# Expert stage: the weights of a group made behind the first dot of the next group

**Trace summary.** The page is one execution under the profiler, slowest core; times in us unless marked ns, Lnnn a source line. Parts: engine busy times, 40 slices in busy tenths (PEclk is TensorE's granted clock), DMA queues, the critical chain, the costliest instruction groups (busy, mean ns, idle before and its releaser), DMA issues.

```text
span 2329.6 us, 22768 instructions
## 1 busy us (share of the span) xinstructions
PE 1783.7 (77%) x4875; PEld 813.8 (35%) x4875; DVE 1218.4 (52%) x3148; ACT 501.8 (22%) x1247; POOL 1284.4 (55%) x1302
## 2 busy tenths in 40 slices
PE   8698898878657777777777777687778778788766
PEld 1154554526233333323333333332223334343422
DVE  1112313312366655665655665566655577777763
ACT  0012212211012121221221221222222123222321
POOL 2000000000057777777777777777777777777764
PEclk9899999986679999999899999999999999999989
DMA  9910000002499999999999999999999999999997
GB/s 371 361 74 27 9 18 25 19 31 57 131 325 349 356 355 352 352 341 356 349 341 356 346 333 355 346 350 343 349 341 350 360 352 360 344 348 369 341 344 274
DMA packets 193856, 650.01 MB, mean 279 GB/s; under 512 B 22589, under 2 KB 29855, under 8 KB 192752
## 3 DMA queue, kind: packets, MB, share of 16 engines
q0 software_dynamic: 156672, 570.49, 66.8%
q1 hardware_dynamic: 36328, 76.50, 9.0%
q10 hardware_dynamic: 792, 2.32, 0.3%
HBM read 641.44 MB, written 8.25 MB: 279 GB/s over the span
## 4 chain that ended last, share of the span: by engine, by line
POOL 25%; issue 21%; DMA 12%; PE 7%; DVE 5%; POOLq 1%; ACT 1%; DVEq 0%; SPq 0%; ACTq 0%
POOL u_rows L1369 13%; DMA v_rows<-in_peer_v_dram,v_idx 12%; POOL v_rows L1369 11%; PE ps_y L1731 6%; DVE u_rows L1528 1%; DMA u_rows<-in_peer_u_dram,u_idx 1%; DVE key_scores_w L1539 1%; POOLq L54 0%; POOLq L56 0%; DVE top L1540 0%; DVE top_i L1541 0%; PE ps_r L1705 0%; DVE top_i L1542 0%; DVE top L1538 0%; PE ps_r L1722 0%
## 5 line engine op out<-in xcount | busy, mean ns | idle before, releaser
L1731 PE MATMUL ps_y<-v_rows,wt_diag 128*128 128x512 f32 x2176 | 1083.9, 627 | 414.1 <-DMA v_rows<-in_peer_v_dram,v_idx 343.8
L1528 DVE CUSTOM_DVE_ANT_0 u_rows<-u_rows,h_cur 128x1024 f32<-128x1024 f32 x544 | 648.5, 1225 | 337.5 <-DMA u_rows<-in_peer_u_dram,u_idx 329.3
L1731 PEld LDWEIGHTS ps_y<-v_rows,wt_diag 128*128 128x128 f32 x2176 | 388.9, 195 | 1035.3 <-issue 992.8
L1369 POOL DMA_INDIRECT u_rows<-in_peer_u_dram,u_idx x544 | 613.5, 1128 | 213.6 <-issue 158.5
L1369 POOL DMA_INDIRECT v_rows<-in_peer_v_dram,v_idx x544 | 602.2, 1107 | 166.6 <-issue 151.1
L421 PE MATMUL ps_z<-w_in,hT 128*128 128x512 f32 (+5 forms) x560 | 235.4, 576 | 13.5 <-DVE hT L570 13.5
L666 POOL TENSOR_TENSOR z_cc_ch<-z_cc_ch 128x256 f32<-128x256 f32 (+1 forms) x5 | 3.6, 725 | 350.5 <-DVE z_cc_ch L607 350.5
L1451 ACT ACTIVATE wt_diag<-ident,wts 128x128 f32<-128x128 f32 x544 | 166.3, 388 | 38.8 <-DVE wts L1534 37.8
L1705 PE MATMUL ps_r<-wq,hT_next 128*128 128x256 f32 (+1 forms) x640 | 149.8, 388 | 6.3 <-ACT hT_next L1431 6.3
L1446 ACT ACTIVATE act_val<-dots 128x8 f32<-128x8 f32 x68 | 14.2, 209 | 620.7 <-DVE dots L1528 620.5
L421 PEld LDWEIGHTS ps_z<-w_in,hT 128*128 128x128 f32 (+1 forms) x560 | 97.3, 178 | 130.7 <-issue 106.4
(11 more groups left out here) (345 smaller groups left out, 1309.3 us busy)
## 6 DMA issues: line engine op xcount, KB each, us to landing
ada_ring<-in_ada_w_dram SPq DMA_DIRECT2D x12, 2048.0 KB
u_rows<-in_peer_u_dram,u_idx POOLq DMA_INDIRECT x544, 6.3
v_rows<-in_peer_v_dram,v_idx POOLq DMA_INDIRECT x544, 6.2
wq<-in_peer_wq_dram SPq DMA_DIRECT2D x4, 2048.0 KB, 18.2
w_in<-in_w_in_dram SPq DMA_DIRECT2D x4, 1668.0 KB, 11.1
w_in<-in_w_in_dram SPq DMA_DIRECT2D x2, 3336.0 KB, 15.7
w_out<-in_w_out_dram SPq DMA_DIRECT2D x1, 4096.0 KB, 16.3
swa_scores<-in_x_prompt_dram SPq DMA_DIRECT2D x4, 512.0 KB
```

Of the source, the lines that this page charges most:

```text
L1369: g.indirect_dma_start(rows[:, j, :], None, table, bass.IndirectOffsetOnAxis(where[:, j:j + 1], 0))\
L1528: v.tensor_tensor_reduce(u_rows[:, j, :], u_rows[:, j, :], h_cur[:, :], 1.0, 0.0, ALU.mult, ALU.add, dots[:, par, j:j + 1]).then_inc(s["u_ ...
L1731: mm = nc.tensor.matmul(ps_y[:, c * 512:(c + 1) * 512], diag[:, par, j, :], v_rows[:, j, c * 512:(c + 1) * 512], start=(first and j == 0), ...
```

**Old kernel.**

| | before |
|---|---|
| time, median of 3 runs | 2340.77 us (2333.51 to 2342.79) |
| profiled execution | 2331.31 us, span 2329.6 us |
| PE busy | 1783.7 us, 77% |
| VectorE (DVE) busy | 1218.4 us, 52% |
| ScalarE (ACT) busy | 501.8 us, 22% |
| GpSimd (POOL) busy | 1284.4 us, 55% |
| L1528 dots, DVE, x544 | 648.5 us, 1225 ns each; idle before 337.5 us |
| L1731 sums, PE, x2176 | 1083.9 us, 627 ns each; idle before 414.1 us |
| gathers (queue q0) | 570.49 MB |

**Task.**

```python
idx = jnp.take_along_axis(cidx, sel, axis=-1)        # 16 experts per head and token
g = jax.nn.softmax(top_s, axis=-1)                   # the gates
u = u_tab[idx]
act = jax.nn.gelu(jnp.einsum('thkd,td->thk', u, xb).astype(jnp.float32))
vv = v_tab[idx]
return jnp.einsum('thk,thkd->td', (g * act).astype(vv.dtype), vv)
```

**Patch.** In `slot` the first dot of group i+1 is taken ahead of `weigh(i)`, and the other dots stay where they were. Slots that have no next dots, or that run `norm`, `begin` or the sample norm (`before`), keep the old order. The four sample groups do not pass through `slot`.

```diff
                 def slot(i, par, gates, pairs=None, keys=None, before=None, dots_next=True):
 
+                    early = 1 if dots_next and not before else 0
+                    take_dots(i + 1, 1 - par, range(0, early))
                     weigh(i, par, gates)
                     if pairs is not None:
                         route_pairs(pairs)
                     if before:
                         before()
                     if dots_next:
-                        take_dots(i + 1, 1 - par, range(0, NB // 2))
+                        take_dots(i + 1, 1 - par, range(early, NB // 2))
                     if keys is not None:
                         route_keys(keys)
                     if dots_next:
```

**Effect.** Run time went up by 1.1%.

With the change the kernel takes 2362.28 us (median of 6 runs, 2358.19 to 2374.29), against 2341.11 us (2328.55 to 2347.01) without it: ratio 1.011, 95% interval 1.0072 to 1.0148. It is slower by 1.1%, some 21 us.

What follows compares the result with a forecast made beforehand. It took DMA transfers to bound the expert stage, with no work removed; 0 to -6 us for earlier U-buffer release and 0 to +5 us for late sums gave 2340 us, range 2330 to 2349 us.

Steps and rivals of the forecast that it cites:

- the transfers set the pace: Expert stage: DMA transfers bound it; a group's gathers, 8.39 MB at 347 GB/s, take 24.2 us, whoever computes when.
- VectorE has time to spare: Expert stage: waiting for the next group's row and about 1.2 us on it use VectorE's spare 80 us per 200.
- An earlier release of a U buffer gives at most 6 us: GpSimd's gathers waited 6.0 us for a dot, so releasing one U buffer earlier gives at most that, 0.3%.
- The wait for the gelu goes and turns into a wait for a row: VectorE ahead of the weights: the 41.7 us gelu wait ends; it waits for the next group's first row instead.
- Late weights are caught up: TensorE's sums start later by a dot or little more, caught up within a few rows; V buffers are wanted a group later.
- term of 0 to +5 us: Expert stage: 0 to +5 us for sums that are late where TensorE was behind already.
- The way to the other side: Pair-routing groups, 32 of 64, start sums 1.23 us late, never regained: 39 us, 2380 us; slower by over 0.5% 0.12.

**Why the prediction was wrong.**

The prediction was 2340 us, within 0.5% of before; the kernel takes 2362.28 us, 1.1% more.

**Main cause.** GpSimd's issuing of gathers sets the pace of the expert stage, and a gather that starts while VectorE is in a dot (a dot product over 1024 elements, 1.23 us) is held up until the dot is over: 1.81 us in place of 0.94 with 1.0 us of the dot left. The change puts more gathers under dots. Their time grew by 36.2 us, of 41.0 us by which the profiled span grew, while GpSimd's idle time ahead of them grew by 1.7 us. (The two profiled executions lie further apart than the medians, 41 us for 21, so the share is to be taken from them and not the size.) Six spans against the kernel before (2329.6 us, gathers 1215.7 us) say the same:

| kernel | gathers, us | change | span, us | change |
|---|---|---|---|---|
| the change | 1251.9 | +36.2 | 2370.6 | +41.0 |
| dot moved in odd groups alone | 1248.4 | +32.7 | 2367.1 | +37.5 |
| dot moved in even groups alone | 1215.6 | -0.1 | 2339.9 | +10.3 |
| before, with only a wait for the next U row ahead of the weights | 1235.5 | +19.8 | 2356.4 | +26.8 |
| before, dots over half the elements | 1067.8 | -147.9 | 2183.1 | -146.5 |
| the change, dots over half the elements | 1078.0 | -137.7 | 2194.4 | -135.2 |

The one row that does not follow is that of the even groups: its 10.3 us are gaps between gathers, and by the medians that kernel is 4 us longer (interval 0 to 0.5%).

**The step that failed: "the transfers set the pace".** It was read from a DMA share of 0.94 to 0.96 and from 8.39 MB per group at 347 GB/s, 24.2 us, "whoever computes when". With it the sum had no term for what a dot's place in time costs a gather: it held 0 to -6 us for an earlier release of a U buffer and 0 to +5 us for late sums, and the missing term is some nine tenths of the loss (36.2 of the 41.0 us between the profiled executions). With dots over half the elements and the same bytes, the kernel took 2184.49 us in place of 2335.19 us, a group 21.96 us, and the DMA engines moved 385 GB/s. So 347 GB/s was what GpSimd asked for, not what the DMA engines could give. The agreement of 24.2 us with the measured 24.27 us was circular: the rate had been taken from the same stretch. The rows of the same stretches also had GpSimd busy for 151 and 153 of 200 us, and the prediction passed over it. Most of the rest of GpSimd's time is the 0.30 us between two gathers and the copies of indices; with a few waits it is 6.31 us of a group. Of GpSimd's idle time ahead of gathers only 48.7 us in the whole kernel was put down to TensorE or VectorE (35.5 and 13.2 us): it had mostly a list to work off.

**VectorE has time to spare.** True, and beside the point. VectorE's dots cost GpSimd time by when they run, not by how much of them there is: there are 544 of 1225 ns in both kernels.

**An earlier release of a U buffer gives at most 6 us.** Right: GpSimd's waits put down to dots went from 13.2 to 11.3 us over the kernel.

**The wait for the gelu goes and turns into a wait for a row.** Right: 41.7 us went to 4.3 us, and waits for U rows rose from 297.6 to 344.3 us.

**Late weights are caught up.** Right but for some 4 us. TensorE waited 70.6 us for diagonals in place of 41.2, and 276.4 us for V rows in place of 320.2, and GpSimd's idle time ahead of gathers hardly moved (380.2 to 381.9 us). With the dot moved in even groups alone, the weights of those groups came 1.9 us later on the mean, and the kernel took 2341.77 us against 2337.71 us. That is the size of the term of 0 to +5 us, for which the prediction had no row.

**The way to the other side.** The prediction had the loss as late sums in the groups that route pairs, 39 us if nothing is won back. The place was right: with the dot moved in those groups alone the kernel took 2361.1 us, beside 2337.71 us for the kernel before. The mechanism was not: with dots over half the elements the order is kept and the weights are still late (1.6 us in even groups and 0.9 us in odd ones), and the loss fell from 21 to 9.1 us, where late sums would have kept it.

**Why it is the odd groups.** For each of the eight dots of an even group, which run in the odd slots and behind them, this is the mean time in us by which the gathers that started under it exceeded their undisturbed 0.94 us:

| dot | 0 | 1 | 2 | 3 | 4 to 7 | sum |
|---|---|---|---|---|---|---|
| before | 0.21 | 0.13 | 0.84 | 0.22 | 1.22 | 2.62 |
| the change | 0.59 | 0.82 | 0.10 | 0.75 | 1.40 | 3.66 |
| odd groups alone | 0.46 | 0.80 | 0.07 | 0.76 | 1.31 | 3.40 |

About 1 us per even group, 32 times, is 33 us, most of what separates the two profiled executions. Of it 0.38 us is the moved dot itself, dot 0, and the rest falls on the dots behind the routing. The moved dot runs by itself and often holds a gather. GpSimd is then released at the end of that dot, the moment from which VectorE also counts: in one stretch of the changed kernel's trace, the weights and the routing take from 1300.85 to 1308.17 us, and the gathers, 1.24 us apart, come to 1308.27, just under the next dot. Before, VectorE first waited 0.51 us for the gelu, and its stack began 0.23 us after a gather had started, which left that gather alone. This reading of the phase fits the means and the traces; no run changed the phase alone, so the order of these offsets is argued. That the loss is gathers held by dots, and that it comes with the dot moved in the odd groups, is shown.

The Trainium skill, SBUF — State Buffer, section "Who interferes with whom", says that a VectorE instruction with two SBUF inputs contends with a GpSimd instruction that reads SBUF, and that the order of issue decides which of the two blocks. The trace agrees for a gather that comes second: with 1.0 us of a dot ahead of it it took 1.81 us in place of 0.94. It shows nothing held the other way: the 297 dots that began while a gather was running took 1.22 us, the others 1.23. The same section infers that a `tensor_tensor`, which has two inputs, leaves the making of descriptors alone. For these gathers, which take their row numbers from SBUF, the measurement decides: two-input dots hold them.

**What to carry to other kernels.**

A DMA share of 0.95 was no bound here, where one engine issues every transfer: add that engine's busy time and its fixed gaps first, and see whether anything but itself ever makes it wait. Where GpSimd issues gathers and VectorE runs long instructions with two inputs in SBUF, a collision cost up to 1.05 us with a VectorE instruction of 1.23 us; shortening them (1225 to 692 ns each, with half of each dot product left out) gave 6.5%, and reordering them lost 1% with no wait to be seen, since the lost time shows as busy time of GpSimd. Removing a wait of half a microsecond is not safe in such a loop, as it shifts one engine's phase against the other's; a wait added ahead of the weights, with no dot moved, cost 0.6% (2353.7 us for 2337.71).

**What the runs showed of the hardware.**

- A gather of 128 rows of 4 KB took 0.94 us of GpSimd alone, and ended about 0.8 us after the end of the VectorE instruction under which it had started (1.21 us with 0.4 us left, 1.81 us with 1.0 us left). Dots, and other products and sums with two inputs over 1024 elements, all do this: under the scaling of the norm (1.28 us, at 1339.75) a gather took 1.87 us. So do those over 256 elements, by less: with 0.34 us left of a sum of two inputs (line 1549) a gather took 1.19 us.
- Instructions with one input did not: 23 gathers that started under the sum over one-hots with 0.33 to 0.54 us of it left, 25 under index searches with 0.25 to 0.40 us left and 20 under `match_replace`, which writes its 128 or 256 elements back, with 0.25 to 0.40 us left took 0.94 us each, in the kernel before between 720 and 2150 us. With 0.4 us left a dot gave 1.21 us.
- The gathers ran at 385 GB/s with a DMA share of 1.00 in the kernel with half dots, where the full kernel had 346 and 347 GB/s at 0.94 and 0.96.
